# Differential attention and grouped mixture of experts: the first gate chunks are loaded in parts, and the causal mask is added by VectorE

### What does this kernel compute?

```python
def attend(inp):                                   # layer 1, blocks of 128 queries
    s = jnp.einsum('bhcqd,bhckd->bhcqk', qb, k).astype(jnp.float32)
    s = jnp.where(kpos[None, :] <= qpos[:, None], s, -jnp.inf)
    p = jax.nn.softmax(s, axis=-1)
    a = p[:, :, 0] - lam_val * p[:, :, 1]
    return jnp.einsum('bhqk,bhkv->bhqv', a.astype(v.dtype), v)
...
def block(xt):                                     # moe_ffn, both layers, blocks of 128 tokens
    probs = jax.nn.softmax((xt @ router_w).astype(jnp.float32), axis=-1)
...
    h = (jax.nn.silu(jnp.einsum('td,edf->tef', xt, w_gate))
         * jnp.einsum('td,edf->tef', xt, w_up))
    h = h * comb[:, :, None].astype(h.dtype)
    return jnp.einsum('tef,efd->td', h, w_down)
```

### What was edited?

The gate chunks of the third pair, which replace those of the first in a stage, are no longer two transfers that wait until the first half of the gate product is done. Each is cut by k into three: k 0, k 1, and k 2 and 3. The first two are issued once TensorE has passed that k, told by a new semaphore `gate_rows`, and their arrival is counted in `rows_in`, for which SyncE waits before it goes on to the other gate chunks.

In the attention the two bf16 products that added the mask are gone. VectorE adds the mask in place in PSUM, to the diagonal blocks (two of 128 columns in each of two banks), before it takes the maxima. Three semaphores for constants become one.

```diff
@@ -607,6 +607,20 @@
                     else:
                         load_part(layer, p, odd, matrix, part, es, p)
 
+            def load_first_gates(layer):
+
+                half = ins["moe_w_gate"].shape[2] // 2
+                for k, rows in enumerate((slice(0, 1), slice(1, 2), slice(2, 4))):
+                    if rows.stop < HALF_K:
+                        sp.wait_ge(gate_rows, PAIRS * layer + k + 1)
+                    else:
+                        sp.wait_ge(*chunk_read(PAIRS * layer + 1, GATE, 0))
+                    for e in range(2):
+                        c = chunk_of(GATE, 0, e)
+                        w = ins["moe_w_gate"][layer, 2 + PAIRS * e, 0:half, :].rearrange("(p k) n -> p k n", p=P)
+                        arrived = rows_in if rows.stop < HALF_K else arrive[chunk_slot(layer, c)]
+                        sp.dma_start(chunk_place(layer, 0, c)[:, rows, :], w[:, rows, :]).then_inc(arrived, 16)
+
             BOTH = (0, 1)
             NEXT_GATES = ((GATE, 0, BOTH), (GATE, 1, BOTH))
             NEXT_UPS = ((UP, 0, BOTH), (UP, 1, BOTH))
...
@@ -636,10 +650,11 @@
                 for p in range(1, PAIRS):
                     if p == 1:
 
-                        load_step(layer, p, p % 2, NEXT_GATES[0:1])
+                        load_first_gates(layer)
                         sp.wait_ge(xe_ps, GATHERS * layer + 1)
                         sp.wait_ge(xr_ready, 2 * layer + 2)
                         load_chunk(layer, 1, 1, UP, 1, 0)
+                        sp.wait_ge(rows_in, 64 * (layer + 1))
                         order = NEXT_GATES[1:] + NEXT_UPS + DOWNS
                     elif p < 3:
                         order = NEXT_GATES + NEXT_UPS + DOWNS
...
@@ -1686,7 +1701,10 @@
 
             def score_maxima(h):
                 u = h % 2
-                dve.wait_ge(s_ps, h + 1)
+                dve.wait_ge(s_ps, 2 * h + 2)
+                diagonal = ps[:, 0:2, :].rearrange("p c (s n) -> p c s n", n=P)[:, :, 0:3:2, :]
+                step(V.tensor_tensor(diagonal, diagonal, amask[:, :].unsqueeze(1).unsqueeze(1).to_broadcast([P, 2, 2, P]),
+                                     ALU.add))
                 V.reduce_max(amx[:, u, 0:2], ps[:, 0:2, 0:P], axis=AX.X)
                 step(V.reduce_max(amx[:, u, 2:4], ps[:, 0:2, P:3 * P], axis=AX.X))
                 V.tensor_scalar(amx[:, u, :], amx[:, u, :], -SCALE, None, ALU.mult).then_inc(s_ready, 1)
...
@@ -2056,6 +2074,8 @@
                                                          weight(odd, matrix, part, 1)[:, k, :])):
                                 last = mm(ps[rows, bank, :], own[:, HALF_K * part + k, rows], w,
                                           start=part == 0 and k == 0, stop=part == 1 and k == HALF_K - 1)
+                            if matrix == GATE and part == 0 and k < 2 and not odd:
+                                last.then_inc(gate_rows, 1)
                         last.then_inc(ends, 1)
 
                 def out_of_hidden(two, odd, part, who, bank_d_free=None):
...
@@ -2242,13 +2262,8 @@
                     pe.wait_ge(p_ready, h)
                 for c in range(2):
                     part = slice(c * DH, (c + 1) * DH)
-                    mm(ps[:, c, 0:P], qT[part, h, 0:P], kT[part, h, 0:P], start=True, stop=False, skip_group_check=True)
-                    mm(ps[:, c, P:3 * P], qT[part, h, P:T], kT[part, h, :], start=False, stop=False, skip_group_check=True)
-                for c in range(2):
-                    both = ps[:, c, 0:4 * P].rearrange("p (s n) -> p s n", n=P)[:, 0:3:2, :]
-                    last = mm(both, ident16[:, :], amask[:, :].unsqueeze(1).to_broadcast([P, 2, P]),
-                              start=False, stop=True, skip_group_check=True)
-                last.then_inc(s_ps, 1)
+                    mm(ps[:, c, 0:P], qT[part, h, 0:P], kT[part, h, 0:P], start=True, stop=True)
+                    mm(ps[:, c, P:3 * P], qT[part, h, P:T], kT[part, h, :], start=True, stop=True).then_inc(s_ps, 1)
 
             def attention_turn(h):
                 pe.wait_ge(a_ready, h + 1)
```

More of the change, by code:

```diff
@@ L277, in build @@
         x_in = [sem(f"x_in{half}") for half in range(2)]
-        zeros_ready = sem("zeros_ready")
+        consts_dve = sem("consts_dve")
         w_first_in = sem("w_first_in")
@@ L339, in build @@
         z_final = sem("z_final")
-        ident_ready = sem("ident_ready")
         xs_ready = sem("xs_ready")
@@ L354, in build @@
         z_act = sem("z_act")
-        fold_ready = sem("fold_ready")
         parts_ps = sem("parts_ps")
@@ L373, in build @@
         gate_ps = sem("gate_ps")
+        gate_rows = sem("gate_rows")
+        rows_in = sem("rows_in")
         silu_ready = sem("silu_ready")
@@ L1273, in residual_projections @@
                     moments(t, 1, added[0] - 1 + t)
-            V.memset(zeros16[:, :], 0.0).then_inc(zeros_ready, 1)
+            V.memset(zeros16[:, :], 0.0).then_inc(consts_dve, 1)
             dve.wait_ge(consts_ready, 1)
-            V.tensor_copy(ident_r[:, :], ident[:, :]).then_inc(ident_ready, 1)
+            V.tensor_copy(ident_r[:, :], ident[:, :]).then_inc(consts_dve, 1)
             for half, bank in enumerate((1, 3)):
@@ L1294, in _ @@
             V.reduce_sum(fold[:, :], ident[:, :].rearrange("p (a c) -> p c a", a=4)[:, 0:E, :], axis=AX.X
-                         ).then_inc(fold_ready, 1)
+                         ).then_inc(consts_dve, 1)
             dve.wait_ge(small_in, SMALL)
@@ L1862, in turn_input @@
                             last.then_inc(tp_ready, 1)
-            pe.wait_ge(zeros_ready, 1)
+            pe.wait_ge(consts_dve, 1)
             for _ in range(34):
@@ L1980, in moe @@
                     last.then_inc(parts_ps, 1)
-                pe.wait_ge(fold_ready, 1)
+                pe.wait_ge(consts_dve, 3)
                 for t in range(TT):
@@ L2151, in moe @@
                     add_up(t, (0,))
-                pe.wait_ge(ident_ready, 1)
+                pe.wait_ge(consts_dve, 2)
                 pe.wait_ge(xs_ready, layer + 1)
```

### What does the profiler show before the change?

How to read it: one execution, slowest core, us unless ns; L and a number is a source line. 1 busy time by engine, 2 the same in 40 slices (tenths; PEclk the granted TensorE clock), 3 DMA queues, 4 the chain that set the end, 5 groups by cost and what they waited for, 6 DMA issues and landing times.

```text
span 708.5 us, 13562 instructions
## 1 busy us (share of the span) xinstructions
PE 692.6 (98%) x5542; PEld 413.0 (58%) x5543; DVE 288.6 (41%) x540; ACT 231.8 (33%) x434; POOL 105.7 (15%) x69
## 2 busy tenths in 40 slices
PE   9999999999999999999999999999999999999994
PEld 7989888864235335335379987886423533533532
DVE  5589956583011112112067676668301111211205
ACT  4466457161111112012064566626111111201202
POOL 3015100019300000000213200001930000000023
PEclk9999999999999999999999999999999999999998
DMA  8999334889999999999999743488999999999992
GB/s 319 297 385 359 141 118 179 319 334 389 420 421 422 421 423 422 422 421 422 416 386 390 268 169 119 179 315 338 386 420 420 422 422 422 422 421 422 422 420 83
DMA packets 51447, 246.16 MB, mean 347 GB/s; under 512 B 6265, under 2 KB 6610, under 8 KB 26834
## 3 DMA queue, kind: packets, MB, share of 16 engines
q1 hardware_dynamic: 51410, 245.65, 86.7%
HBM read 244.58 MB, written 1.05 MB: 347 GB/s over the span
## 4 chain that ended last, share of the span: by engine, by line
PE 87%; DMA 8%; DVE 1%; ACT 1%; issue 1%; SPq 0%; POOL 0%; POOLq 0%; DVEq 0%; ACTq 0%
PE ps L2057 27%; PE ps L1847 15%; PE ps L2071 14%; PE ps L1842 13%; DMA tail<-in_moe_w_up 8%; PE ps L2019 4%; PE ps L2038 3%; PE ps L1797 2%; PE ps L1775 1%; PE ps L2027 1%; PE ps L2108 1%; DMA x_sb<-in_x 1%; ACT xT L856 1%; DVE stats L1664 1%; PE ps L1882 1%
## 5 line engine op out<-in xcount | busy, mean ns | idle before, releaser
L2057 PE MATMUL ps<-weights,scratch 128*32 128x512 f32 (+1 forms) x1536 | 167.8, 592 | 0.0
L2057 PEld LDWEIGHTS ps<-weights,scratch 128*32 128x32 f32 x1536 | 50.0, 110 | 113.8 <-issue 113.8
L2071 PE MATMUL ps<-weights,scratch 128*32 128x512 f32 (+1 forms) x1024 | 113.6, 594 | 0.0
L1187 DVE TENSOR_TENSOR ring_lo<-weights,w_hi 128x2048 fp32r<-128x2048 f32 x36 | 83.1, 2326 | 14.7 <-ACT w_hi L812 14.5
L1640 DVE TENSOR_TENSOR scratch<-ps,early 128x512 f32<-128x512 f32 x16 | 11.1, 692 | 183.9 <-PE ps L2057 183.9
L812 ACT ACTIVATE w_hi<-weights 128x2048 fp32r<-128x2048 f32 x35 | 66.6, 1915 | 25.6 <-PE ps L1847 15.6
L2071 PEld LDWEIGHTS ps<-weights,scratch 128*32 128x32 f32 x1024 | 31.5, 110 | 70.3 <-issue 70.3
L1652 DVE SCALAR_TENSOR_TENSOR rounded<-ps,gslot,rounded 128x512 fp32r<-128x512 f32 x32 | 24.0, 751 | 92.1 <-ACT rounded L1057 92.1
L2057 PE MATMUL ps<-tail,scratch 128*32 128x512 f32 (+1 forms) x512 | 56.8, 592 | 2.0 <-DMA tail<-in_moe_w_up 2.0
L1057 ACT ACTIVATE rounded<-ps,gslot 128x512 fp32r<-128x512 f32 x32 | 22.0, 688 | 88.9 <-PE ps L2071 88.9
L760 POOL TENSOR_TENSOR early<-rounded,gate_of 128x256 f32<-128x256 f32 x14 | 8.6, 616 | 280.8 <-PE ps L2126 279.9
(11 more groups left out here) (278 smaller groups left out, 973.4 us busy)
## 6 DMA issues: line engine op xcount, KB each, us to landing
weights<-in_moe_w_gate SPq DMA_DIRECT2D x64, 1024.0 KB, 15.4
weights<-in_moe_w_down SPq DMA_DIRECT2D x64, 1024.0 KB, 14.0
weights<-in_moe_w_up SPq DMA_DIRECT2D x32, 1024.0 KB, 15.0
tail<-in_moe_w_up SPq DMA_DIRECT2D x32, 1024.0 KB, 20.4
weights<-in_a_w_in SPq DMA_DIRECT2D x15, 1024.0 KB, 12.8
weights<-in_kv_w SPq DMA_DIRECT2D x8, 1024.0 KB, 15.3
weights<-in_a_w_out SPq DMA_DIRECT2D x4, 1024.0 KB, 14.6
weights<-in_b_w_q SPq DMA_DIRECT2D x4, 1024.0 KB, 15.1
```

The source lines that it names most:

```text
L1187: V.tensor_tensor(low_part(i), ring[:, piece_slot(i), :, :], w_hi[:, i % HI, :, :].bitcast(F32), ALU.subtract).then_inc(lo_ready, 1)
L2057: last = mm(ps[rows, bank, :], own[:, HALF_K * part + k, rows], w, start=part == 0 and k == 0, stop=part == 1 and k == HALF_K - 1)
L2071: last = mm(ps[rows, bank, :], hT[:, 2 * part + k, rows], w, start=part == 0 and k == 0, stop=part == 1 and k == 1)
```

### What were the times without the change?

| | |
|---|---|
| time, median of 3 (lowest to highest) | 709.13 us (708.81 to 710.08) |
| profiled execution, own time / span | 710.35 us / 708.5 us |
| TensorE matmul busy | 692.6 us (98%) |
| VectorE busy | 288.6 us (41%) |
| ScalarE busy | 231.8 us (33%) |
| GpSimd busy | 105.7 us (15%) |
| DMA | 246.16 MB, mean 347 GB/s |
| mean granted TensorE clock | 0.996 |

### Faster or slower?

Run time stayed within half a per cent, up by 0.5%.

The changed kernel took 712.52 us, the median of five runs (711.55 to 712.92), and the kernel before 708.81 us in the five runs beside it. The ratio is 1.005, with a 95% interval of 1.0039 to 1.006. It became slower by 3.7 us, where I had forecast 707.4 us.

What follows compares the result with a forecast made beforehand. Transfers were taken to bound each expert stage, and VectorE, with the add, to become slower than TensorE in the attention. 709.13 - 2.2 (gate chunks) + 0.4 (attention) = 707.4 us, 8 in 10 between 705.6 and 709.1.

Steps and rivals of the forecast that it cites:

- TensorE gains by losing the mask products: In the attention, TensorE loses the mask products, some 0.23 us per head by the timeline, 1.8 us over eight heads.
- VectorE becomes the slower engine: In the attention, VectorE gains an add of about 0.71 us per head with its wait, and becomes slower than TensorE.
- the forecast's cycle: VectorE's low parts, maxima, weights and copies take 6.3 to 7.2 us of TensorE's 7.0 to 7.3, before the add's 0.71.
- The exponentials release the scores no earlier than before: In the attention, VectorE's backlog grows per head; by the seventh the exponentials free the scores no earlier, eating 1.4 us.
- The add behind the last head delays the turning by 0.4 us: Behind the attention's last head, the add stands in the chain to the scaled output and delays the turning by 0.4 us.
- The gate chunks in parts give back 2.2 us: In the expert stages, 1 MB requested earlier fills some 2.4 us of dry queue and covers both waits: about -2.2 us.
- The strongest way to the other side: Early 2 KB pieces move slowly, giving back only 0.5 us; the chain behind the eighth head stretches 1.5 us: 710.2 us.
- the way with the backlog absorbed: In the attention, VectorE's backlog is absorbed instead of eating the gain: 705.4 us in all.

### Why was the prediction wrong?

The change was forecast to save 1.7 us and cost 3.7 us, so the forecast missed by 5.4 us. Some 3.3 us of that lie in the attention, forecast at +0.4 us, and 2.2 us in the gate chunks, whose gain did not come.

The main cause of the measured 3.7 us is this. The mask add of 0.7 us per head makes VectorE the slowest engine of the attention, and two things that TensorE needs stand behind VectorE's growing backlog. One is VectorE's copy of the second four heads' queries. The other is ScalarE's squares and copy of the first head pair, which wait their turn behind the seventh head's exponentials, and these wait for VectorE's maxima. With the mask part alone put on the kernel before, the time was 712.48 us against 708.77 us, and TensorE waited 1.5 us for the first and 2.1 us for the second, and then ran for some 4 us largely at the lower clock. With ScalarE's squares ahead of the exponentials it took 709.88 us, and with the copy moved into VectorE's idle time as well 708.54 us (beside 708.67 us before).

- **TensorE gains by losing the mask products: right, a little too large.** I put 0.23 us per head, 1.8 us in all. With the products taken out and no add anywhere, the attention stage was 1.40 us shorter, 0.17 us per head: part of the 0.23 us between the scores and the next work is not the products' own.
- **VectorE becomes the slower engine: right.** The add took 0.69 us, and the seventh head's began at 438.42 us, where the maxima had begun at 437.35 us in a trace that lay 1.6 us later. VectorE was thus 2.7 us behind by then, which is about what the forecast's cycle gives: an add of 0.73 us in six heads, less the 1.2 us that VectorE had idled before their maxima, is 3.2 us as an estimate.
- **"The exponentials release the scores no earlier than before", and so the backlog only eats the gain: this is the step that failed.** It followed the backlog to one place, the banks of the scores. That wait never came to matter. I forecast +0.4 us for the attention; the mask part alone made it 3.95 us longer. What I left out are the other works in the same queues. On VectorE the queries' copy has its place behind the fourth head's weights, and TensorE needs it before the fifth head's scores: 1.5 us. On ScalarE the first pair's outputs have theirs behind the seventh head's exponentials, and TensorE needs their bank: 2.06 us, where it had waited 0.2 us before. Apart from that, the forecast's own terms (1.8 us gained, 1.4 us eaten, 0.4 us for the last head) add up to 0 and not to +0.4 us.
- **The clock: not in the sum.** With the mask part alone, after TensorE had stood idle for 2.06 us, the granted clock was 0.76 and 0.50 in the two stretches of 2 us from 444 us (0.50 is the 1.2 GHz level). From the products of the third and fourth head to the turning of the seventh that kernel took 7.69 us (443.58 to 451.27), and 6.15 us with the squares moved, where the clock stayed at 1.00: about 1.5 us. The run with the squares moved took away wait and slow stretch together, so the 1.5 us are read from the traces and were not tested alone. The Trainium skill, "TensorE: Matmul & The Clock Gate", section "HAM oscillation — how this bites in real kernels", says that a wait of TensorE between bursts can cost a stretch at the lower clock behind it; the waits of its case are about 3 to 5 us long. This case's trace agrees, with 0.50 behind a wait that was shorter, 2.06 us. Not every wait does it: behind the one of 1.5 us the clock stayed at 1.00. Together, -1.4 for the products, +1.5 for the copy, +1.9 for the squares, +1.5 for the clock and 0.3 for the third head's weights make 3.8 of the 3.95 us.
- **The add behind the last head delays the turning by 0.4 us: right.** With the squares moved, TensorE waited 0.35 us there for the eighth head's exponentials; in the changed kernel it was 0.25 us.
- **The gate chunks in parts give back 2.2 us: wrong.** With the gate chunks in parts and the mask left to TensorE, the kernel took 708.78 us against 708.77 us. The head start was sized right: over pieces that were requested late, the early requests had moved 1.0 to 1.1 MB more after 10 us, some 2.4 us of transfer. What the sum lacked is the price of the pieces; I had priced them at the steady 422 GB/s. With transfers of 256 and 512 KB in place of 1 MB, all requested no earlier than the whole chunks, 1.28 and 1.25 MB were moved in the first 10 us of the two expert stages instead of 2.11 MB, and the kernel took 715.23 us against 708.67 us. Part of that price may be SyncE's: it issued the six pieces in 2.9 us where two whole chunks take 0.8 us, and it waited 4.1 us for the first pieces to arrive before it asked for the next gate chunks, 4.8 us later in the stage than before. The queue then still held about 1.2 MB of earlier requests, so the slow movement is the likelier cause; no run took the wait away to show it. In the changed kernel the wait was 0.7 and 1.1 us. The Trainium skill, "DMA: Bandwidth & Descriptors", section "Rules for kernel authors", asks for at least 1 MiB per DMA for the highest bandwidth; the trace agrees: from 8 to 10 us after the start of the first expert stage, with the DMA engines busy all the time, 319 GB/s were moved with the pieces requested late and 422 GB/s with the whole chunks.
- **The strongest way to the other side named both terms, and missed size and place.** I gave it 710.2 us, with early parts that move slowly and give back only 0.5 us, and the chain behind the eighth head longer by 1.5 us. The parts were slow, but the loss in the attention came before the eighth head's scores, through the orders of VectorE and ScalarE. (Its terms add up to 710.1 us; those of the way with the backlog absorbed to 705.5 us and not 705.4.)

One thing stays open. The early parts were still 0.2 MB ahead of the whole chunks 20 us after the start of a stage, yet the last up chunks were multiplied 0.4 and 0.2 us later than before. The pieces requested late were 1.1 and 1.0 MB behind by then, more than after 10 us, which is 2.4 to 2.6 us of transfer, and they cost 3.3 and 2.9 us. So 0.5 to 1 us per stage is not in the bytes: by the time of the last up chunks some 0.2 to 0.3 MB more had been moved with pieces than with whole chunks, early or late. That some of the 16 DMA engines run ahead of the others, so that a chunk is complete only with the slowest of them, would fit, and was not tried.

### What carries over to other kernels?

When work moves to an engine that has room on average, write down its cycle beside that of the engine it feeds; if it becomes the longer one, follow the backlog to every consumer in the same queue, and on to what stands behind a waiting operation in the next engine's queue, not only to the wait that the moved work feeds. Often the remedy is an order: here, with whole gate chunks, two lines moved took the loss of 3.7 us away, though they did not win the 1.4 us that the missing products are worth. A transfer cut in pieces has a price of its own; compare it with the idle time of the queue that the earlier request fills, and look also at what the issuing engine has to wait for because of the cut.

### What did the runs show of the hardware?

- The same 2 MB of gate chunks, cut into pieces of 256 and 512 KB, cost 0.83 to 0.86 MB of what the queue moved in 10 us (2.0 us at its steady rate), and the stage's last chunks about 3 us; SyncE's slower issue and later requests may be part of both. In one stretch of 2 us the pieces moved 130 GB/s with the DMA engines busy for 0.67 of the time, where whole chunks moved 434 GB/s at 1.03.
- SyncE issued six pieces of 256 and 512 KB in 2.90 us, and two chunks of 1 MB in 0.80 us.
- A single wait of TensorE of 2.06 us was followed by two stretches of 2 us with granted clocks of 0.76 and 0.50, which cost about 1.5 us more; one of 1.5 us in the same kernel was not. In the changed kernel, with a wait of 2.07 us, two stretches of 2 us had 0.57 and 0.58.
- VectorE's add in place in PSUM over 128x512 took 0.69 us, as long as its copy of 128x512 out of PSUM (0.689 us).
